# Sequence tiles of 512 and 704 in place of 576 and 640 in a macaron layer, the first in one PSUM bank

**Profiler page.** How to read it: one execution, slowest core, us unless ns; L and a number is a source line. 1 busy time by engine, 2 the same in 40 slices (tenths; PEclk the granted TensorE clock), 3 DMA queues, 4 the chain that set the end, 5 groups by cost and what they waited for, 6 DMA issues and landing times.

```text
span 3008.3 us, 48105 instructions; the slowest of 8 cores (3002.4 to 3008.3 us)
## 1 busy us (share of the span) xinstructions
PE 2978.1 (99%) x17142; PEld 1676.1 (56%) x17142; DVE 2395.2 (80%) x2479; ACT 761.9 (25%) x998; POOL 530.3 (18%) x1004
## 2 busy tenths in 40 slices
PE   8999999999999999999999999999999999999998
PEld 6755567775444444444444444445664445457776
DVE  5489995999999539999996338999997269999443
ACT  3221233422123313112123213112123131124313
POOL 2211122221111111111111111111211111112220
PEclk9999999999999999999999999999999999999999
DMA  9997699999557676568757677556996675559974
GB/s 183 181 173 94 85 169 160 170 138 184 81 84 133 82 149 114 81 88 156 137 81 136 83 121 128 78 79 102 202 155 83 103 111 81 86 87 169 154 117 91
DMA packets 167272, 367.63 MB, mean 122 GB/s; under 512 B 18048, under 2 KB 20224, under 8 KB 167040
## 3 DMA queue, kind: packets, MB, share of 16 engines
q0 software_dynamic: 144000, 277.94, 65.0%
q1 hardware_dynamic: 22896, 86.45, 9.8%
q10 hardware_dynamic: 144, 0.17, 0.0%
HBM read 608.80 MB, written 33.55 MB: 214 GB/s over the span
## 4 chain that ended last, share of the span: by engine, by line
PE 94%; DVE 2%; issue 2%; DMA 1%; ACT 1%; DVEq 0%; SPq 0%; ACTq 0%; POOLq 0%
PE ps L1077 93%; DMA wring<-wpack 1%; PE ps L1028 1%; DMA hT<-xT 0%; PE ps L1039 0%; DVE acc L1425 0%; DVE uT L1409 0%; DVE ff L1495 0%; ACT L1174 0%; DVE region L1485 0%; DVE region L1501 0%; ACT rs L1179 0%; ACT rs L1174 0%; DVE abuf L1416 0%; DVE hT L1362 0%
## 5 line engine op out<-in xcount | busy, mean ns | idle before, releaser
L1077 PE MATMUL ps<-uT,wring 128*128 128x480 bf16 (+2 forms) x11168 | 1970.2, 338 | 6.1 <-DVE abuf L1416 5.2
L1077 PEld LDWEIGHTS ps<-uT,wring 128*128 128x128 bf16 x11168 | 1092.6, 98 | 864.6 <-issue 9.4
L1425 DVE SCALAR_TENSOR_TENSOR acc<-abuf,vecs_sb,acc 128x960 f32<-128x960 f32 (+2 forms) x1200 | 1226.7, 1079 | 13.4 <-ACT acc L1210 1.3
L1545 POOL DMA_DIRECT2D wring<-wpack x1000 | 530.1, 531 | 2435.1 <-PE ps L1077 2390.7
L1077 PE MATMUL ps<-region,wring 128*128 128x480 bf16 (+2 forms) x4072 | 718.7, 337 | 3.3 <-DMA wring<-wpack 2.2
L1077 PEld LDWEIGHTS ps<-region,wring 128*128 128x128 bf16 x4072 | 398.1, 98 | 314.1 <-issue 4.4
L1100 ACT ACTIVATE ff<-ps 128x960 f32<-128x960 f32 (+2 forms) x198 | 172.7, 872 | 866.8 <-PE ps L1077 866.7
L1294 DVE TENSOR_TENSOR region<-ff,ps 128x960 bf16<-128x960 f32 (+2 forms) x220 | 223.2, 1015 | 91.5 <-PE ps L1077 90.1
L1077 PE MATMUL ps<-acc,wring 128*128 128x480 bf16 (+2 forms) x1632 | 276.8, 328 | 0.9 <-ACT acc L1110 0.5
L1077 PEld LDWEIGHTS ps<-acc,wring 128*128 128x128 bf16 x1632 | 159.2, 98 | 111.9 <-issue 2.8
L1310 DVE SCALAR_TENSOR_TENSOR hT<-ps,hT 128x960 f32<-128x960 f32 (+2 forms) x140 | 146.8, 1048 | 13.5 <-PE ps L1077 13.1
(11 more groups left out here) (92 smaller groups left out, 928.3 us busy)
## 6 DMA issues: line engine op xcount, KB each, us to landing
wring<-wpack POOLq DMA_DIRECT2D x840, 256.0 KB, 5.2
wring<-wpack POOLq DMA_DIRECT2D x160, 352.0 KB, 4.6
hT<-xT SPq DMA_DIRECT2D x12, 960.0 KB, 19.3
h<-hT SPq DMA_DIRECT2D x12, 960.0 KB, 10.3
region<-xT SPq DMA_DIRECT2D x24, 480.0 KB, 9.6
hT<-h SPq DMA_DIRECT2D x12, 960.0 KB, 6.7
outT<-hT SPq DMA_DIRECT2D x12, 960.0 KB, 13.3
acc<-xT SPq DMA_DIRECT2D x8, 480.0 KB, 9.9
```

The costliest lines, as they stand in the source:

```text
L1077: last = pe.matmul(ps[:, h * BANK:h * BANK + n], lhsT=lhs, rhs=rhs[:, h * n:(h + 1) * n], start=(k == order[0]), stop=(k == order[-1]))
L1425: dve.scalar_tensor_tensor(out=a, in0=ab_at(m, j, k, TL[m]), scalar=vcol(V_ADW + j * CA + k), in1=a, op0=ALU.mult, op1=ALU.add).then_inc(m ...
L1545: pool.dma_start(out=wring[:, r:r + ne], in_=w_d[:, a:a + ne]).then_inc(s_w[n % NW], 16)
```

**Timings so far.**

| what | value |
|---|---|
| median of 3 runs | 3007.95 us (3007.47 to 3008.38) |
| the profiled execution's own time | 3009.81 us |
| its span, slowest of 8 cores | 3008.3 us (cores 3002.4 to 3008.3) |
| PE busy | 2978.1 us, 99% |
| DVE busy | 2395.2 us, 80% |
| ACT busy | 761.9 us, 25% |
| weight loads | 840 of 256 KB and 160 of 352 KB |
| PE waiting for weight loads | 2.2 us in 2 waits |

**Reference program.**

```python
def swiglu(x, w_gate, w_up, w_down):
    return (jax.nn.silu(x @ w_gate) * (x @ w_up)) @ w_down      # 1024 -> 2816 -> 1024

h = h + 0.5 * swiglu(rmsnorm(h, ffn1_norm), ...)
u = rmsnorm(h, mix_norm)
a_val, a_gate, b_B, b_C, b_x, g_a, g_b = jnp.split(u @ w_in, SPLITS, axis=-1)
a = causal_depthwise_conv(a_val * jax.nn.sigmoid(a_gate), a_dw_w) + a_dw_b     # 31 taps
y_a = jax.nn.silu(layernorm(a, a_ln_g, a_ln_b)) @ a_w_out
y_b = (b_B * causal_depthwise_conv(b_C * b_x, b_conv_w)) @ b_w_out             # 3 taps
h = h + (jax.nn.sigmoid(g_a) * y_a + jax.nn.sigmoid(g_b) * y_b) @ w_o
h = h + 0.5 * swiglu(rmsnorm(h, ffn2_norm), ...)
return rmsnorm(h, final_norm)
```

**Change tried.** Tile 0 gets 512 columns and the last tile 704. `banks(t)` says how many banks a tile takes: a tile of up to 512 columns goes through one matmul for each block of weights, into one bank. The last tile's parts become 372 and 332 columns instead of 400 and 240. Four further edits come along: the loads of x for tile 1's norm (`xa`) are tied to later steps of the first FFN; in the last norm the squares of four channel blocks instead of two go straight to the matmul with ones, and they are kept in `acc`; in the last tile's LayerNorm one channel block instead of two does so; and mixer A's gate column is computed ahead of its value column.

```diff
-TL = [576, 960, 960, 960, 640]
+TL = [512, 960, 960, 960, 704]
-DIRECT.update({("x", 0): 4, ("W", LT - 1): 2, ("W", LT): 2, ("Y", LT): 2})
-LN_OWN = {LT: 2}
+DIRECT.update({("x", 0): 4, ("W", LT - 1): 2, ("W", LT): 2, ("Y", LT): 4})
+LN_OWN = {LT: 1}
-PART = (400, TL[NT - 1] - 400)
-PART_AT = (0, 400)
+PART = (372, TL[NT - 1] - 372)
+PART_AT = (0, 372)
-    EARLY = {("W", 3): 0.7}
+    EARLY = {("W", 3): 0.7, (0,): 0.4}
+def banks(t):
+    return 1 if TL[t] <= BANK else 2
 def pe_ns(n, t):
-    return n * (TL[t] / 2 / 2.4 + 2.5) * 1e-3
+    return n * (TL[t] / 2 / 2.4 + 1.25 * banks(t)) * 1e-3
 def XA_AFTER(k):
-    return 2 * k + 1
+    return (6, 8, 10, 11, 12, 13, 14, 15)[k]
...
-            o.add("pe", ("av", m, j), pe_ns(16, m), ([("um", m, k) for k in range(KC)] if j == 0 else []) + [old])
-            o.add("pe", ("ag", m, j), pe_ns(16, m))
-            o.side.append([("av", m, j), ("ag", m, j)])
+            o.add("pe", ("ag", m, j), pe_ns(16, m), ([("um", m, k) for k in range(KC)] if j == 0 else []) + [old])
+            o.add("pe", ("av", m, j), pe_ns(16, m))
+            o.side.append([("ag", m, j), ("av", m, j)])
...
         def ps3(ev):
-            n = TL[tile_of(ev)] // 2
-            return in_slot(ev)[:].rearrange("p (h n) -> p h n", h=2)[:, :, 0:n]
+            b = banks(tile_of(ev))
+            return in_slot(ev)[:, 0:b * BANK].rearrange("p (h n) -> p h n", h=b)[:, :, 0:TL[tile_of(ev)] // b]
...
-                n, ps, g = TL[t] // 2, in_slot(ev), group[ev]
+                n, ps, g = TL[t] // banks(t), in_slot(ev), group[ev]
...
-                        last = pe.matmul(ps[:, 0:n], lhsT=ones[:], rhs=fs_hi(("yq", k, h), n), start=False, stop=(k == KC - 1))
+                        last = pe.matmul(ps[:, 0:n], lhsT=ones[:], rhs=half(acc_hi(k, t), h), start=False, stop=(k == KC - 1))
...
-                    for h in range(2):
+                    for h in range(banks(t)):
                         last = pe.matmul(ps[:, h * BANK:h * BANK + n], lhsT=lhs, rhs=rhs[:, h * n:(h + 1) * n],
                                          start=(k == order[0]), stop=(k == order[-1]))
```

More of the change, by code:

```diff
@@ L458, in last_scale, with last_sum @@
     return [("um", t, KC - 1) if kind == "M" else ("fin", t, KC - 1)]
+def last_sum(h):
+    k = KC - 1 - DIRECT["Y", LT]
+    return ("ys", k, h) if k in HALVED else ("sum", "Y", LT, k)
 def rs_freed_by(n):
@@ L561, in last_part @@
                 own = direct("Y", t, d)
-                o.add("act", ("yq", d, h), act_us(t) * share, [("rh", d, h), ("yld", 0)], ring="fs",
-                      until=("yst", h) if own else ("ys", d, h))
+                o.add("act", ("yq", d, h), act_us(t) * share, [("rh", d, h), ("yld", 0)], ring=None if own else "fs",
+                      until=("ys", d, h))
                 if not own:
                     o.add("dve", ("ys", d, h), dve_us(t) * share, [("yq", d, h), ("sum", "Y", t, d - 1) if d == first else ("ys", d - 1, h)], 1)
-            o.add("dve", ("ylo", h), dve_us(t) * share, [("ys", KC - 1 - DIRECT["Y", t], h)], 1, ring="fs", until=("yst", h))
+            o.add("dve", ("ylo", h), dve_us(t) * share, [last_sum(h)], 1, ring="fs", until=("yst", h))
             o.add("pe", ("yst", h), 2 * pe_ns(2 + DIRECT["Y", t], t) * share, [("ylo", h)] + [("yq", d, h) for d in HALVED if direct("Y", t, d)])
@@ L664, in mixer_rest @@
         o.pace["wo", m, 0] = {("mm", m, n8): 0.9 * pe_ns(14, m)}
-        o.pace["av", m, 0] = {("um", m, n8): 0.9 * pe_ns(14, m)}
+        o.pace["ag", m, 0] = {("um", m, n8): 0.9 * pe_ns(14, m)}
         for i in range(KC):
@@ L834, in build @@
         place.append(pos)
-        olds = [m for m in held[pos:pos + nb] if m is not None]
+        olds = [m for m in held[pos:pos + nb] if m is not None] + ([n - NW] if n >= NW else [])
         freed_by.append(max(olds, default=None))
-        assert n < NW or freed_by[n] >= n - NW
         held[pos:pos + nb] = [n] * nb
@@ L909, in ps3 @@
         def ps3(ev):
-            n = TL[tile_of(ev)] // 2
-            return in_slot(ev)[:].rearrange("p (h n) -> p h n", h=2)[:, :, 0:n]
+            b = banks(tile_of(ev))
+            return in_slot(ev)[:, 0:b * BANK].rearrange("p (h n) -> p h n", h=b)[:, :, 0:TL[tile_of(ev)] // b]
         def two(ap):
-            return ap.rearrange("p (h n) -> p h n", h=2)
+            return ap.rearrange("p (h n) -> p h n", h=1 if ap.shape[-1] <= BANK else 2)
         def a_f(f, t):
@@ L1059, in tensor_program @@
                     elif kind in ("av", "ag", "bx", "bc", "bb", "gb", "ga"):
-                        if kind == "av" and ev[2] == 0:
+                        if kind == "ag" and ev[2] == 0:
                             pe.wait_ge(*done("um", t, k))
@@ L1118, in scalar_program @@
                     act.wait_ge(*done("rh", k, h))
-                    if o.prior[ev]:
+                    own = direct("Y", LT, k)
+                    if not own and o.prior[ev]:
                         act.wait_ge(*done(*o.prior[ev]))
-                    n = PART[h]
-                    act.activation(out=fs_hi(ev, n) if direct("Y", LT, k) else fs_at(ev, n), in_=half(hT[:, k, :], h),
+                    act.activation(out=half(acc_hi(k, LT), h) if own else fs_at(ev, PART[h]), in_=half(hT[:, k, :], h),
                                    func=AF.Square).then_inc(mine, 1)
@@ L1348, in vector_program @@
                     h = ev[1]
-                    dve.wait_ge(*done("ys", KC - 1 - DIRECT["Y", LT], h))
+                    dve.wait_ge(*done(*last_sum(h)))
                     if o.prior[ev]:
```

**Estimate beforehand.** TensorE was taken to bound the kernel nearly everywhere, busy for 99% of the span. The terms -9 - 1 + 1 + 3.5 + 1 gave about -5 us, so 3003 us, between 2996 and 3011.

**After the run.** The edit hardly moved the run time (+0.35%).

The changed kernel is slower: 3018.1 us median of five runs, 1.0035 times the kernel before (3007.8 us), with a 95% interval of 1.0023 to 1.0048. The profiled span is 3016.5 us on the slowest core instead of 3008.3; the median of the eight cores' spans is 3014.9 us instead of 3005.0.

A forecast was written before the change was run, and what follows sets the result against it.

The forecast's parts named there:

- The gain on TensorE: Tile 0 and last tile: column costs cancel; 1,696 matmuls fewer at 5.3 ns each gain 9 us on TensorE's path.
- The weight loads: First FFN of tile 0: weights wanted at 150 GB/s instead of 131, DMA engines already full; 3 to 4 us of new waits.
- an even balance of bytes over the stage: First FFN, finishing about 17 us sooner: the same bytes, about 23 MB in 128 us, just what was moved.
- later loads of x only shift the demand: First FFN: starting the second tile's x later shifts the demand for bytes but does not remove it.
- the feared starvation: Tile 0's mixer and second FFN: strongest contrary case, loads starve both, two such stages at 8 us each, ending at 3016 us.
- The last mixer: Last tile: VectorE has a wider convolution, counted as 1 us of loss.
- the gate column first and the other small edits move little: Mixer A's gate column first and fewer DVE sums at the end: said to move little, with no size given.
- The start: Start of the kernel: the first load of x shrinks by a ninth of its 12 us, worth 1 us.
- The end: After the last matmul: second part of 332 columns instead of 240, longer row operations, 1 us back.

**Why the prediction was wrong.**

It said 3003 us, 5 us faster; the kernel became about 10 us slower (3018.1 us, 1.0035 of before, interval 1.0023 to 1.0048). **The main cause is that tiles of 512 and 704 columns made TensorE wait, or run at half clock, for about 18 us more in three stages (the first FFN and the mixer of tile 0, and the mixer of the last tile), while the single matmul per weight block saved it only 4.2 us.** With the other edits alone, at the tiles of before, the kernel took 0.9977 of its time before; with the three waits lightened by small edits (one of which leaves most of a load of x out) the changed kernel came down from 3019.3 to 3006.7 us on one chip. Below, the loss of a stage is its length less the own time of its matmuls at full clock, as the median of the 8 cores.

- **The gain on TensorE: counted as 9 us, is 4.2.** The step took a group's busy time, divided it by the count, and read 5.3 ns of fixed cost per matmul. Unbroken stretches of the chain give 122.5 ns for 288 columns and 202.5 for 480, so 2.5 ns per matmul; 1,696 matmuls fewer save 4.2 us, and the matmuls' own time, worked out with these 2.5 ns, falls from 2962.7 to 2958.5 us. A group's busy time holds more than the matmuls' spacing: 1414.7 us for 6,912 matmuls of 480 columns is 204.7 ns each, where a stretch shows 202.5. The Trainium skill, "TensorE: Matmul & The Clock Gate", section "Wait — 56ns, not 53.3ns?", states the same 2.5 ns as a fixed cost of each matmul; these traces agree.

- **The weight loads: right cause, counted as 3 to 4 us, was about 5.** TensorE asked for 152 GB/s of weights (256 KB in 8 x 216 ns) instead of 134 (in 16 x 122.5 ns) while the second tile's x came in as well, with the DMA engines full in both kernels. The first FFN lost 8.7 us instead of 2.3. With 3.7 MB of that x left out it lost 1.8, and the whole kernel took 1.0006 of the time before. Of the 6.4 us more, about 1.3 are not the weights' but a wait for VectorE (1.1 us in the profile) that stayed when they came in time; the forecast did not have it. The step took an even balance of bytes over the stage for a small wait; the ring starts empty there, so a late load is lost at once, an explanation that no run tests by itself. The forecast held that later loads of x only shift the demand; at the tiles of before, where all other edits were tried, these loads among them, the stage lost 0.4 us instead of 2.3. In the mixer and second FFN of tile 0 the feared starvation did not come (of 6.3 us of waits for weights 5.8 lay in the first FFN), probably because the stage ahead, with 960 columns for each block, had filled the ring; that the 3016 us named for that case lie near the measured time is luck. The run with little x moved 163 to 165 GB/s between 60 and 110 us, nearly all weights that are read as float32 and written as bf16, so about 328 GB/s read, an estimate. The Trainium skill, "DMA: Bandwidth & Descriptors", section "Bandwidth", gives about 358 GB/s for a core whose neighbour on the same HBM also streams. The estimate is near that figure.

- **Tile 0's mixer: not foreseen, 5.9 us.** The shorter tile's convolution ended earlier, so the scheduler put its LayerNorm mean into mixer B's third block of channels, where it had come after all eight. That took one of four PSUM slots in turn, and a block waited 4.1 us for VectorE; the granted clock then stood at 1.2 GHz for 6.8 us on the slowest core. With the mean held back by 6 us the stage lost 4.4 us instead of 9.1 and the clock stayed at 2.4 GHz on seven of eight cores. The tiles of before with all other edits lose as much there (4.4 us on the die whose clock was full), so the 1.2 us that are left over the 3.2 of before come with those edits.

- **The last mixer: counted as 1 us, was 6.0.** The step took a wider convolution for a small load on VectorE, though before the change that engine was already busy for 79.3 of the 80 us up to 2760 us, 35 us of them with that convolution (after the length of the stretch, the row has TensorE's matmuls, its weight loads and VectorE):

```profile
2680.00:2760.00 80.00, 79.27 (x517) 50.25 (x515) 79.26 (x93) 26.32 (x45) 17.59 (x34) 1.00 0.82 140
```

With 704 columns, and one LayerNorm block fewer on TensorE, the eight inputs of an output matmul came one by one, seven of them 0.4 us late each, and here too the clock fell. With two blocks on TensorE the loss was 3.9 us instead of 7.5.

- **What the prediction left out on the good side: 5.6 us.** That the gate column first and the other small edits move little was wrong of the edits together: the waits of value and gate columns on VectorE, 5.2 us before, are gone, also with the other edits alone, and the stages from tile 0's second FFN to tile 3's lost 1.5 us instead of 7.1. The old tiles with all other edits gained as well, 0.23%.

- **Start and end.** The start was right, 1.0 us earlier at the first gate matmul. The end was counted as 1 us back and cost 2.3: the last FFN with its norm lost 0.7 us more, and from the norm's last matmul to the end it took 9.9 us instead of 8.3.

The sum by stages is -4.2 - 1.0 + 6.4 + 5.9 - 5.6 + 6.0 + 0.7 + 1.6 = +9.8 us, beside 9.9 us between the medians of the eight cores' spans. What stays open is the rest of the last mixer: 3.9 us with two blocks on TensorE against 1.5 before, where TensorE waited for mixer B's product (1.7 us) and the LayerNorm's activation (0.8); that VectorE is behind there with 704 columns fits, but no run shows it apart.

**What to carry to other kernels.**

Read what a matmul costs from a stretch in which they follow one another, not from a group's busy time over its count; the difference here doubled the expected gain. A tile size in a kernel that streams its weights sets the demand for bytes per second and the order in which side work falls due, so price the stage with the fewest columns against what the DMA engines move when full, above all where the ring of weights starts empty. When buffers go round in turn, one extra user between two groups can cost more than its own time. And add up the stages to the end of the span, on the median core: here the last stretch, behind all matmuls, had grown by 1.6 us.

**What the runs showed of the hardware.**

A short wait cost more than its length. In the mixer of tile 0 TensorE was idle for 4.1 us; the granted clock fell to 1.2 GHz 1.1 us before that wait ended and stood there for 6.8 us, so 5.7 us of work ran at half clock on the slowest core, at most 2.9 us more. In the last mixer the engine was never idle for more than 0.43 us at a time, yet seven such gaps in a row, with 0.46 us of matmuls between them, were followed by 1.2 GHz on all eight cores: on the slowest, 16 matmuls took 3.92 us instead of 2.55. The Trainium skill, "TensorE: Matmul & The Clock Gate", section "What's actually happening", says that the clock follows how busy the engine has lately been; both falls agree.
